# Two conditioning slabs of layer 1 move behind the sums of the two wide norms, in place of three pairs of constants' products each

### What does this kernel compute?

```python
for l in range(DEPTH):                                  # DEPTH = 2
    mod = silu_c @ w_ada[l] + b_ada[l]                  # conditioning, [1024] x [1024, 6144]
    mod_c = silu_cc @ w_ada[l] + b_ada[l]
    a_x = modulate(rms_norm(h_x, g_mix[l]), sh1, sc1)
    a_c = modulate(rms_norm(h_c, g_mix[l]), csh1, csc1)
    y_x, y_c = mixer(a_x, a_c, w_in[l], ...)
    h_x = h_x + gt1 * y_x
    f_x = modulate(rms_norm(h_x, g_ffn[l]), sh2, sc2)
    h_x = h_x + gt2 * conv_ffn(f_x, w_up[l], ..., w_down[l])
    ...                                                 # the same for h_c where l == 0
```

### Which lines change?

One more slab of `self.late` is taken behind the sums of both wide norms, with two pairs of constants' products instead of five. The feed-forward between them takes seven slabs from `self.late` instead of nine, and its pacing goes from 17 to 15 filler steps.

```diff
         self.weave(self.ffn(f"c{l}", ("w_up", l), ("w_down", l), T, lambda k: ("xlo", b, k), "up_conv", "res", (l, 5), nrm),
-                   itertools.chain(self.ada(1, 0, 16), itertools.islice(self.late, 9)) if l == 0 else iter(()), 32, 17, l == 0)
+                   itertools.chain(self.ada(1, 0, 16), itertools.islice(self.late, 7)) if l == 0 else iter(()), 32, 15, l == 0)
...
         if name in ("ffn0", "mix1"):
-            plan.fill(1, 5, name)
+            plan.fill(2, 2, name)
```

### What does the profiler show before the change?

The page is one execution under the profiler, slowest core; times in us unless marked ns, Lnnn a source line. Parts: engine busy times, 40 slices in busy tenths (PEclk is TensorE's granted clock), DMA queues, the critical chain, the costliest instruction groups (busy, mean ns, idle before and its releaser), DMA issues.

```text
span 2621.6 us, 42097 instructions
## 1 busy us (share of the span) xinstructions
PE 2514.5 (96%) x17758; PEld 2227.6 (85%) x17758; DVE 1566.3 (60%) x2690; ACT 1223.8 (47%) x2024; POOL 190.2 (7%) x234
## 2 busy tenths in 40 slices
PE   7999999999999999999999999999999999988999
PEld 4866777777777777888889999998999999976999
DVE  3244345346655554545678877667666766766665
ACT  5244534335333334454465564455544644565543
POOL 0000000010000001000010010000100100044100
PEclk9999999999999999999999999999999999999999
DMA  8235422224434443233456546543465456531553
GB/s 280 65 105 175 155 79 74 89 97 145 145 129 145 141 133 129 89 105 114 152 167 204 184 164 209 191 147 129 135 203 183 160 191 200 162 108 43 184 193 129
DMA packets 337116, 382.13 MB, mean 146 GB/s; under 512 B 7392, under 2 KB 301280, under 8 KB 336928
## 3 DMA queue, kind: packets, MB, share of 16 engines
q1 hardware_dynamic: 334384, 370.37, 43.1%
q0 software_dynamic: 2544, 9.06, 1.1%
HBM read 378.36 MB, written 1.05 MB: 145 GB/s over the span
## 4 chain that ended last, share of the span: by engine, by line
PE 82%; DVE 8%; ACT 7%; issue 1%; DMA 1%; POOL 1%; SPq 0%; ACTq 0%; POOLq 0%; DVEq 0%
PE PS L1359 22%; PE PS L1361 21%; PE PS L1360 21%; DVE WL L2067 2%; ACT WH L1738 2%; PE PS L1396 1%; PE PS L1409 1%; PE PS L1397 1%; PE PS L1398 1%; PE PS L1376 1%; PE PS L1499 1%; POOL GT L1302 1%; PE PS L1380 1%; PE PS L1377 1%; PE PS L1474 1%
## 5 line engine op out<-in xcount | busy, mean ns | idle before, releaser
L2067 DVE TENSOR_TENSOR WL<-RAWB,WH 128x1024 fp32r<-128x1024 f32 (+1 forms) x611 | 737.3, 1214 | 495.5 <-ACT WH L1738 494.4
L1359 PE MATMUL PS<-AH,WH 128*128 128x256 f32 (+1 forms) x2912 | 908.7, 312 | 3.1 <-DVE WL L2067 2.9
L1361 PE MATMUL PS<-AH,WL 128*128 128x256 f32 (+1 forms) x2912 | 897.2, 308 | 0.0
L1360 PE MATMUL PS<-AL,WH 128*128 128x256 f32 (+1 forms) x2912 | 894.7, 307 | 0.0
L1738 ACT ACTIVATE WH<-RAWB 128x1024 fp32r<-128x1024 f32 (+1 forms) x611 | 625.4, 1036 | 278.3 <-PE PS L1361 192.9
L1359 PEld LDWEIGHTS PS<-AH,WH 128*128 128x128 f32 x2912 | 546.7, 188 | 54.4 <-issue 20.1
L1361 PEld LDWEIGHTS PS<-AH,WL 128*128 128x128 f32 x2912 | 547.0, 188 | 31.8
L1360 PEld LDWEIGHTS PS<-AL,WH 128*128 128x128 f32 x2912 | 546.9, 188 | 29.9 <-issue 0.5
L1359 PE MATMUL PS<-BH,WH 128*128 128x256 f32 (+1 forms) x1440 | 445.8, 310 | 1.9 <-DVE H L2260 1.1
L1361 PE MATMUL PS<-BH,WL 128*128 128x256 f32 (+1 forms) x1440 | 439.4, 305 | 0.0
L1360 PE MATMUL PS<-BL,WH 128*128 128x256 f32 (+1 forms) x1440 | 438.3, 304 | 0.0
(11 more groups left out here) (312 smaller groups left out, 2693.0 us busy)
## 6 DMA issues: line engine op xcount, KB each, us to landing
RAWB<-in_f_in SPq DMA_DIRECT2D x88, 1024.0 KB, 5.1
RAWB<-in_w_in SPq DMA_DIRECT2D x52, 1024.0 KB, 5.1
RAWB<-in_w_ada SPq DMA_DIRECT2D x48, 1024.0 KB, 5.3
RAWB<-in_w_up SPq DMA_DIRECT2D x44, 1024.0 KB, 5.6
RAWB<-in_f_out SPq DMA_DIRECT2D x40, 1024.0 KB, 5.0
RAWB<-in_w_down SPq DMA_DIRECT2D x21, 1024.0 KB, 5.5
RAWB<-in_sb_qkv SPq DMA_DIRECT2D x12, 1024.0 KB, 5.1
RAWB<-in_w_out SPq DMA_DIRECT2D x8, 1024.0 KB, 5.2
```

The costliest lines, as they stand in the source:

```text
L1359: pe.matmul(out, h, xh[:, 0:T], start=k == 0, stop=False)
L1360: pe.matmul(out, h, xl[:, 0:T], start=False, stop=False)
L1361: i = pe.matmul(out, l, xh[:, 0:T], start=False, stop=k == g.kt - 1)
L2067: dve.tensor_tensor(c.part("WL", p), c.raw(p.slab)[:, k0:k1, c0:c1], c.part("WH", p).bitcast(F32), ALU.subtract).then_inc(up("lo", ("lo", ...
```

### How long did it take before?

| | us |
|---|---|
| median of 3 runs | 2631.54 |
| lowest, highest | 2628.36, 2634.66 |
| the profiled execution | 2623.35 |
| its span in the profile | 2621.6 |
| PE busy | 2514.5 (96%) |
| DVE busy | 1566.3 (60%) |
| ACT busy | 1223.8 (47%) |
| share of PE in the chain of waits | 82% |

### What did the forecast say?

At the wide norms everything was taken to hang on one chain from sums to low part, in the feed-forward weave on PE. 2 x 3.9 - 2.1 = +5.7 us gave 2637.5 us, range 2631.5 to 2644.

### Did it help?

| | before | after |
|---|---|---|
| median of 12 executions, us | 2631.77 | 2638.46 |
| lowest, us | 2626.33 | 2634.84 |
| span of the profiled execution, us | 2621.6 | 2634.5 |

The account below looks back on a forecast made before the run.

Parts of the forecast that it names:

- The delay at the first norm: First wide norm: late w_up slab lands and is rounded ahead of the norm's products; PE starts 3.9 us later.
- The delay at the second norm: Second wide norm: same order as at the first, so the same 3.9 us later start of PE counted again.
- The gain between the norms: Feed-forward weave, where PE is the limit: two slabs moved out, 2 x 1.0 = 2.1 us gained.
- The shorter filler: Behind the sums: 1.46 us of constants' products out, a slab of about 1.0 us in; worth up to half a microsecond.
- The clock: After PE's idle stretch, grown from 2.9 to nearly 7 us, a lower clock may add a little, within the range.
- The way out to no slowdown: At both norms the lone slab lands in 3 us, delay about 2.0 us each, time 2633 us; same 0.35.

### Why was the prediction right?

The prediction was 2637.5 us, from a sum of +5.7 us; the medians moved by +6.7 us, to 2638.46. It had given "slower" a chance of 0.58. The main cause of the loss is the one it named. Three conditioning slabs in a row fill the ring of three raw buffers, so the first slab of the next matrix is issued only when PE has finished the first of them: 0.8 us ahead of PE's second product of the sums (L1440), where it was 16 us ahead before. Its landing (5.19 us), its first high part (1.06 us) and its two low parts (2.36 us) then stand in front of the norm's products. With the same two slabs and two pairs of products behind the sums, but no slab ahead of them, the loss was gone (ratio to before 0.9999); with the slabs moved and the five pairs of products kept it was all there (1.0032).

Point by point:

- *The delay at the first norm.* Forecast 3.9 us, measured 3.75; the terms of the forecast add up to 602.4 us and a delay of 3.7, which it rounded up. The forecast chain (landing, a high part, two low parts, product, shift, rounding, low part) is the chain of the trace, piece by piece, and it now bypasses the sums and the root.
- *The delay at the second norm.* The prediction counted the first norm's 3.9 us again; it measured 5.05. This is the mis-sized term: it is 1.15 us short, where the whole sum of +5.7 us is 1.0 us short. The w_in slab took 6.06 us to land against 5.19 for the w_up slab. At the second norm GpSimd's queue issues a load of 512 KB for the constants of the transforms at 995.52 us, 0.9 us ahead of it, and the two are in flight together. The same pair of landings is 6.12 against 5.25 us with the five pairs of constants' products put back, and before the change, when the first w_in slab was issued at 975.90 us, well ahead of that load, it landed in 5.1 us. No run took the load away, and landings scatter (one of 7.8 us is told above), so its share is argued from the traces only. The Trainium skill says, in "DMA: Bandwidth & Descriptors", section "Issuing engines are not separate DMA queues", that transfers issued by different engines share the same 16 DMA engines and interleave; the 0.87 us between the two landings agrees with that. Of the other 0.43 us, 0.27 is that the stretch was shorter here before, 7.03 us from the sums to the next matrix against 7.30; the rest lies between the slab's rounding and PE's start (6.83 us here, 6.67 at the first norm).
- *The gain between the norms.* Forecast -2.1 us for two slabs fewer, measured -2.14. The size is right partly by luck. In the trace a slab takes 1.1 us out of PE's stream of products. Besides the two slabs, two of the ten turnings of conditioning rows (four transposes each) left this stretch (about 0.44 us each) and two waits of 1.1 and 0.4 us vanished. Against that, one new wait came up, of 2.58 us. As I read the trace, the changed spacing of the slabs makes PE come round to a PSUM bank that holds a conditioning sum which ACT, behind the gating of a chunk of the feed-forward, has not yet copied out:

```profile
808.59 0.40 PE L1361 MATMUL PS<-BH,WL 128*128 128x512 f32 x1
...
810.94 0.58 ACT L1749 ACTIVATE SQ<-PS 128x512 f32<-128x512 f32 x1
...
811.57 0.51 PE L1359 MATMUL PS<-BH,WH 128*128 128x512 f32 x1 [2.58 <-ACT SQ L1749]
```

  PE stands from 808.99 to 811.57 us and goes on 0.05 us after ACT's copy. The wait is in the traces of all three kernels with seven slabs and 15 filler steps in the stretch, and in none of those with nine and 17. No kernel was run to isolate it.
- *The shorter filler.* The prediction said that the last constants' product was just on the path before, and that an equally long filler would be worth little. Taking three pairs away alone let PE start 1.29 and 1.12 us sooner in the trace, so they were on the path, though the times (2627.95 us against 2628.58) neither show nor exclude a gain of that size. Once the slab is late they are not: with them put back in the changed kernel PE started 0.05 us later.
- *The clock.* The prediction left a little for a lower clock in its range and put nothing for it in the sum. That was right, but the clock did not hold: the granted clock was 0.50 for 3.4 us at the first norm before and for 6.8 us after. The added low stretch fell on an idle PE (last section).
- *The way out to no slowdown.* A landing in 3 us did not come; the lone slab took 5.19 us. The step was also mis-worked: with 2.3 us less landing its own sum leaves a delay of 1.4 to 1.6 us, not 2.0.

### What carries over to other kernels?

Work that is slipped in as filler also takes a place in every ring it passes through. Count how many buffers in a row the filler holds, and what is the first real load behind them; once their number reaches the depth of the ring, that load is bound to the progress of the filler. The Trainium skill, in "DMA: Bandwidth & Descriptors", section "Rules for kernel authors", says to issue a transfer early, compute, and wait for it late; here the same slabs cost 6.7 us or nothing according to whether the load behind them was issued when the first of three was done or 16 us ahead of the sums' second product.

When a load must come late, look at what stands behind it on the engines that go in order. Letting DVE work on what was ready while the slab landed and was rounded took back 3.75 of the 6.66 us in the trace without moving the load. Then look at the chain again: at one of the two norms the landing had left it, and DVE's own work was the limit.

### What did the runs show of the hardware?

The idle stretch of PE grew from 2.92 to 6.71 us and the clock did go down earlier, but the first stage of the next matrix was no slower. Two lines each for stretches of PE's work, from its first product of the next matrix to the turning of the conditioning rows; the columns are the stretch, its length, busy us and instructions of PE, weight loads, DVE, ACT and POOL, granted clock, DMA share and GB/s. Before:

```profile
598.67:611.51 12.84, 12.84 (x50) 10.35 (x51) 10.80 (x19) 11.61 (x22) 0.00 (x0) 0.87 0.20 63
999.11:1009.92 10.81, 8.84 (x48) 7.48 (x49) 9.02 (x18) 10.62 (x21) 0.00 (x0) 0.84 0.34 107
```

After:

```profile
606.00:618.86 12.86, 12.86 (x50) 10.40 (x51) 10.95 (x19) 11.77 (x22) 0.00 (x0) 0.86 0.13 42
1009.35:1020.20 10.85, 8.47 (x49) 7.36 (x50) 9.06 (x18) 10.66 (x21) 0.00 (x0) 0.86 0.14 45
```

The stage takes 12.84 and 12.86 us at the first norm, and 10.81 and 10.85 us at the second. The mean granted clock over it is 0.87 and 0.86, and 0.84 and 0.86. Before, PE restarted at the full 2.4 GHz at the first norm (granted clock 1.00 from 599 to 600 us) and ran at 1.2 GHz soon after (0.50 from 600.1 to 603.5 us). After, the clock had fallen within the idle stretch (0.50 from 602.7 to 606 us) and stayed there for PE's first products (0.50 from 606 to 609.5 us). So PE worked through about as long a low stretch in both, 3.4 and 3.5 us; what the longer idling added to the low stretch fell on an idle engine.
